# Attention keys and values token-major, gates and last scores in column groups, weights loaded in pairs

### What is the reference?

```python
z = rmsnorm(h, g_pre_mix) @ w_in + b_in
mq, mk, mv, mi, mf, mo, aq, ak, av, ga, gb = split_sections(z)
hm = mlstm_chunkwise(mq, mk, mv, mi, log_sigmoid(mf))          # 8 heads, a gated linear recurrence
ya = headnorm(hm) * mh_norm * sigmoid(mo)
yb = swa_sink_attention(aq, ak, av, sinks)                     # 32 heads of 64, 4 key/value heads, window
y  = (sigmoid(ga) * (ya @ w_a) + sigmoid(gb) * (yb @ w_b)) @ w_out
h  = h + rmsnorm(y, g_post_mix)
h  = h + rmsnorm(conv_ffn(rmsnorm(h, g_pre_ffn), w_up, conv_w, conv_b, w_down), g_post_ffn)
```

### What was edited?

The units come in pairs, two units side by side in each partition's 16 KB row in memory. The ring has 12 unit buffers, as six pairs; the first two units and the last two are loaded singly. A pair is issued when both of its buffers are free, and TensorE waits for the whole pair. For the attention keys and values, the tokens are stationary and all 512 weight columns move, into one bank for each half of the 208 tokens; the keys are then copied out and transposed. The gates and the scores of the last 16 tokens each use four column groups for every fourth of the 16 k tiles, are copied out by ScalarE, and are summed by a fold matmul. The row maxima are multiplied by a mask for each head on VectorE and spread by one matmul with ones, where there were eight small ones. One unit of the `gb` weights is placed ahead of the `v` weights, and `op_a` shares another tile's memory.

```diff
-GATE_ROWS = 40
+GATE_COLS, F_ROW = 32, 32
+GATE_ROWS = F_ROW + M_HEADS
...
-    every += units("ga", *range(4)) + units("gb", 0, 1) + units("wb", *range(4)) + units("v", *range(4)) + units("gb", 2, 3)
+    every += units("ga", *range(4)) + units("gb", 0, 1) + units("wb", *range(4)) + units("gb", 2) + units("v", *range(4)) + units("gb", 3)
...
-RAW = 11
-
-FLIGHT = {u: 5 if u < N - 24 else 4 if u < N - 12 else 3 for u in range(N - 40, N)}
+PAIRS = 6
+RAW = 2 * PAIRS
+assert N % RAW == N % RAW // 2 * 2
+SINGLE = {0: 0, 1: 1, N - 2: 2}
+
+FLIGHT = {pair: 3 if pair < N // 2 - 10 else 2 for pair in range(N // 2 - 20, N // 2)}
...
-SCORE_AT = {LAST["k"] + 2 + i: divmod(i, SCORE_PIECES) for i in range(len(SEQ_PARTS) * SCORE_PIECES)}
-DEN_AT = max(SCORE_AT) + 3
+SCORE_AT = {LAST["k"] + 2 + i: divmod(i, SCORE_PIECES) for i in range(2 * SCORE_PIECES)}
+SHORT_AT = max(SCORE_AT) + 2
+SCORED_AT = {**{u: c for u, (c, piece) in SCORE_AT.items() if piece == SCORE_PIECES - 1}, SHORT_AT + 1: 2}
+DEN_AT = SHORT_AT + 4
...
+    return np.ascontiguousarray(stream.reshape(N // 2, 2, P, UNIT).transpose(0, 2, 1, 3))
...
+        u_heads, m_heads = f_soft, f_neg
+
+        def by_head(v):
+
+            return v[:].rearrange("p (h t) -> p h t", h=M_HEADS)
+
...
+        def full(u):
+
+            if u in SINGLE:
+                return single_full[SINGLE[u]], 16
+            turn, slot = divmod(u // 2, PAIRS)
+            return pair_full[slot], 16 * (turn if slot == 0 else turn + 1)
...
-            def load(u):
-                before = u - RAW
-                if before >= 0:
-
-                    name, b, q_, per = UNITS[before]
-                    if name == "akv":
-                        sp.wait_ge(akv_done, q_ + 1)
-                    elif name == "k":
-                        sp.wait_ge(qw_done, 2 * b + 2)
-                    else:
-                        sp.wait_ge(unit_done, PLAIN_NO[before])
-                if u in FLIGHT:
-                    landed = u - FLIGHT[u]
-                    sp.wait_ge(raw_full[landed % RAW], 16 * (landed // RAW + 1))
-                if u == N - 1:
-                    for piece in range(2):
-                        part_of = slice(piece * UNIT // 2, (piece + 1) * UNIT // 2)
-                        sp.dma_start(raw[:, u % RAW, part_of], w[u][:, part_of]).then_inc(last_full[piece], 16)
-                else:
-                    sp.dma_start(raw[:, u % RAW, :], w[u]).then_inc(raw_full[u % RAW], 16)
-
-            load(0)
+            def free(pair):
+
+                for before in (2 * pair - RAW, 2 * pair - RAW + 1):
+                    if before >= 0:
+                        name, b, q_, per = UNITS[before]
+                        if name == "akv":
+                            sp.wait_ge(akv_done, q_ + 1)
+                        elif name == "k":
+                            sp.wait_ge(qw_done, 2 * b + 2)
+                        else:
+                            sp.wait_ge(unit_done, PLAIN_NO[before])
+                if pair in FLIGHT:
+                    sp.wait_ge(*full(2 * (pair - FLIGHT[pair])))
+
+            def load_pair(pair):
+                free(pair)
+                slot = 2 * (pair % PAIRS)
+                sp.dma_start(raw[:, slot:slot + 2, :], w[pair]).then_inc(pair_full[pair % PAIRS], 16)
+
+            def load_single(u):
+                sp.dma_start(raw[:, u % RAW, :], w[u // 2][:, u % 2, :]).then_inc(single_full[SINGLE[u]], 16)
+
+            load_single(0)
             for n in range(4):
                 sp.dma_start(xn[:, 4 * n:4 * n + 4, :], x_feature_d[:, 4 * n:4 * n + 4, :]).then_inc(x_in[n], 16)
-            for u in range(1, RAW):
-                load(u)
+            load_single(1)
+            for pair in range(1, PAIRS):
+                load_pair(pair)
             sp.wait_ge(ss_done, 1)
             sp.dma_start(x_tok[:], x_token_d[0:2 * P, :].rearrange("(c p) d -> p c d", p=P)).then_inc(x_rows_in, 16)
             sp.dma_start(x_last[:], x_token_d[2 * P:T, :]).then_inc(x_last_in, 16)
-            for u in range(RAW, N):
-                load(u)
+            for pair in range(PAIRS, N // 2 - 1):
+                load_pair(pair)
+            free(N // 2 - 1)
...
+                if u == GATES_AT + 1:
+                    act.wait_ge(gates_done, 1)
+                    nc.scalar.copy(gate_in[:], X[1][:, 0:T]).then_inc(gates_copied, 1)
...
+                if u == SHORT_AT + 1:
+                    act.wait_ge(scores_done, 3)
+                    nc.scalar.copy(score_in[:], X[0][:, 0:HQ]).then_inc(scores_copied, 1)
...
-                    nc.vector.tensor_tensor(m_row[:], b_cum[:], u_max[:], ALU.add).then_inc(rows_ready, 1)
+                    step.did(nc.vector.tensor_tensor(m_row[:], b_cum[:], u_max[:], ALU.add))
+                    dve.wait_ge(sel_ready, 1)
+                    step.did(nc.vector.tensor_tensor(by_head(u_heads), over_tiles(u_max[:, Q0:T], M_HEADS), sel[:], ALU.mult))
+                    step.wait()
+                    nc.vector.tensor_tensor(by_head(m_heads), over_tiles(m_row[:, Q0:T], M_HEADS), sel[:], ALU.mult).then_inc(rows_ready, 1)
...
                 if u == KEYS_AT:
 
                     dve.wait_ge(akv_done, PER)
+                    for c, (k0, n) in enumerate(KEY_PARTS):
+                        nc.vector.tensor_copy(k_tok[0:n, c, :], X[2 + c][0:n, 0:A_KV * DH]).then_inc(kt_ready, 1)
+                        nc.vector.tensor_tensor(v_tok[0:n, c, :], X[2 + c][0:n, A_KV * DH:BLK], b_av[0:n, :], ALU.add).then_inc(v_ready, 1)
+                if u == KEYS_AT + 1:
+                    dve.wait_ge(k_turned, 1)
...
             def attention_weights(u):
 
                 q_ = UNITS[u][2]
-                pe.wait_ge(raw_full[u % RAW], 16 * (u // RAW + 1))
+                pe.wait_ge(*full(u))
                 for kk in range(UK):
                     k = q_ * UK + kk
                     w_k = raw[:, u % RAW, kk * BLK:(kk + 1) * BLK]
-                    for ct in range(2):
-                        nc.tensor.matmul(X[2][:, ct * NK:(ct + 1) * NK], w_k[:, ct * P:(ct + 1) * P], xn[:, k, KEY0:TX],
-                                         start=(k == 0 and ct == 0), stop=(k == KT - 1 and ct == 1))
                     for c, (k0, n) in enumerate(KEY_PARTS):
-                        last = nc.tensor.matmul(X[3][0:n, c * A_KV * DH:(c + 1) * A_KV * DH], xn[:, k, KEY0 + k0:KEY0 + k0 + n],
-                                                w_k[:, 2 * P:2 * P + A_KV * DH], start=(k == 0 and c == 0), stop=(k == KT - 1 and c == 1))
...
-                        last = nc.tensor.matmul(X[1][0:GATE_ROWS, 0:T], w_gate[:, k, :], xn[:, k, 0:T], start=(k == 0), stop=(k == KT - 1))
+                        at = GATE_COLS * (k % 4)
+                        last = nc.tensor.matmul(X[1][at:at + GATE_COLS, 0:T], w_gate[:, k, :], xn[:, k, 0:T], start=(k < 4), stop=(k >= KT - 4))
                     last.then_inc(gates_done, 1)
+                if u == GATES_AT + 1:
+                    pe.wait_ge(gates_copied, 1)
+                    nc.tensor.matmul(X[1][0:M_HEADS, 0:T], fold_four[:, 0:M_HEADS], gate_in[:], start=True, stop=True)
+                    nc.tensor.matmul(X[1][F_ROW:GATE_ROWS, 0:T], fold_four[:, M_HEADS:2 * M_HEADS], gate_in[:], start=True, stop=True).then_inc(gates_folded, 1)
...
-                    for row_, ps in ((u_max, X[0]), (m_row, X[1][:, 32:32 + HQ])):
-                        for head in range(M_HEADS):
-                            nc.tensor.matmul(ps[:, head * NQ:(head + 1) * NQ], sel[:, head, :], row_[:, Q0:T], start=True, stop=True)
+                    for heads, ps in ((u_heads, X[0][:, 0:HQ]), (m_heads, X[1][:, 32:32 + HQ])):
+                        nc.tensor.matmul(ps, ones[0:M_HEADS, :], heads[:], start=True, stop=True)
...
+                if u == KEYS_AT:
+
+                    pe.wait_ge(kt_ready, 2)
+                    pe.wait_ge(v_ready, 2)
+                    for ct in range(2):
+                        for c, (k0, n) in enumerate(KEY_PARTS):
+                            last = nc.tensor.transpose(X[2][:, ct * NK + k0:ct * NK + k0 + n], k_tok[0:n, c, ct * P:(ct + 1) * P], ident[0:n, 0:n])
+                    last.then_inc(k_turned, 1)
...
-                    if c == 2:
-                        pe.wait_ge(probs_ready, 1)
...
+                if u == SHORT_AT:
+                    pe.wait_ge(probs_ready, 1)
+                    for k in range(KT):
+                        at = OWN * (k % 4)
+                        last = nc.tensor.matmul(X[0][at:at + OWN, 0:HQ], xn[:, k, 2 * P:2 * P + OWN], q_w[:, k, :, :].rearrange("p h t -> p (h t)"),
+                                                start=(k < 4), stop=(k >= KT - 4))
+                    last.then_inc(scores_done, 1)
+                if u == SHORT_AT + 1:
+                    pe.wait_ge(scores_copied, 1)
+                    nc.tensor.matmul(X[0][0:OWN, 0:HQ], fold_four[:], score_in[:], start=True, stop=True).then_inc(scores_folded, 1)
```

(45 more changed lines are left out.)

13 lines of the change are left out of this document (6 added, 7 removed).

### Where does the old version spend its time?

How to read it: one execution, slowest core, us unless ns; L and a number is a source line. 1 busy time by engine, 2 the same in 40 slices (tenths; PEclk the granted TensorE clock), 3 DMA queues, 4 the chain that set the end, 5 groups by cost and what they waited for, 6 DMA issues and landing times.

```text
span 915.4 us, 11081 instructions; the slowest of 8 cores (899.0 to 915.4 us)
## 1 busy us (share of the span) xinstructions
PE 734.5 (80%) x3951; PEld 297.0 (32%) x3951; DVE 186.3 (20%) x512; ACT 85.9 (9%) x205; POOL 7.2 (1%) x21
## 2 busy tenths in 40 slices
PE   4889999999999999976776876766766767566665
PEld 2455655554343335522222222222222222011122
DVE  0421042422121112121111322221222222000001
ACT  2010011311011100020000200000000000000000
POOL 1000000000000000000000000000000000000000
PEclk9897888888899999999999799999999999555555
DMA  8999999996699999999999999999999999999995
GB/s 273 344 343 326 349 321 337 344 345 222 231 323 340 347 345 328 345 347 342 325 346 352 338 337 339 347 342 325 352 345 336 332 347 345 339 337 342 350 336 174
DMA packets 42614, 300.58 MB, mean 328 GB/s; under 512 B 4966, under 2 KB 5418, under 8 KB 6578
## 3 DMA queue, kind: packets, MB, share of 16 engines
q1 hardware_dynamic: 41632, 298.88, 95.9%
q10 hardware_dynamic: 930, 0.99, 0.4%
HBM read 299.59 MB, written 0.26 MB: 328 GB/s over the span
## 4 chain that ended last, share of the span: by engine, by line
DMA 50%; PE 45%; DVE 3%; issue 1%; ACT 1%; SPq 0%; POOL 0%; DVEq 0%; POOLq 0%; ACTq 0%
DMA raw<-w 49%; PE ps_acc L939 22%; PE ps_acc L933 3%; PE ps_x L1062 3%; PE ps_x L1082 3%; PE ps_fold L1008 3%; PE ps_x L972 2%; PE ps_x L953 2%; PE ps_x L950 1%; DMA xn<-x_feature 1%; PE ps_x L1025 1%; PE ps_x L1037 1%; PE ps_x L1096 1%; DVE xn L698 1%; PE ps_x L1046 1%
## 5 line engine op out<-in xcount | busy, mean ns | idle before, releaser
L939 PE MATMUL ps_acc<-raw,op_x 128*34 128x512 f32 x1280 | 320.8, 628 | 90.1 <-DMA raw<-w 75.0
L939 PEld LDWEIGHTS ps_acc<-raw,op_x 128*34 128x34 f32 x1280 | 73.2, 115 | 278.1 <-issue 275.9
L687 DVE COPY folded_in<-ps_acc 34x512 f32<-34x512 f32 (+2 forms) x59 | 39.9, 676 | 430.6 <-PE ps_acc L939 330.1
L936 PE MATMUL ps_acc<-raw,g_op 128*32 128x512 f32 x264 | 61.1, 1014 | 34.4 <-DMA raw<-w 34.3
L495 ACT COPY folded_in<-ps_acc 34x512 f32<-34x512 f32 (+2 forms) x59 | 33.3, 565 | 464.1 <-PE ps_acc L939 359.3
L939 PE MATMUL ps_acc<-raw,op_b 128*34 128x512 f32 x256 | 61.3, 610 | 12.5 <-DMA raw<-w 10.0
L1008 PEld LDWEIGHTS ps_fold<-fold_two,folded_in 128*128 128x128 f32 x416 | 52.6, 198 | 44.5 <-issue 44.2
L1008 PE MATMUL ps_fold<-fold_two,folded_in 128*128 128x34 f32 x416 | 58.3, 286 | 4.4 <-DVE folded_in L687 4.4
L939 PE MATMUL ps_acc<-raw,op_a 128*34 128x512 f32 x128 | 32.1, 624 | 13.3 <-DMA raw<-w 10.8
L936 PEld LDWEIGHTS ps_acc<-raw,g_op 128*32 128x32 f32 x264 | 7.4, 137 | 79.8 <-issue 79.6
L939 PEld LDWEIGHTS ps_acc<-raw,op_b 128*34 128x34 f32 x256 | 14.8, 112 | 48.8 <-issue 48.6
(11 more groups left out here) (183 smaller groups left out, 408.0 us busy)
## 6 DMA issues: line engine op xcount, KB each, us to landing
raw<-w SPq DMA_DIRECT2D x279, 1024.0 KB, 24.3
xn<-x_feature SPq DMA_DIRECT2D x4, 640.0 KB, 15.5
x_tok<-x_token SPq DMA_DIRECT2D x1, 2048.0 KB, 31.2
raw<-w SPq DMA_DIRECT2D x2, 512.0 KB, 9.3
w_gate<-w_gate ACTq DMA_DIRECT2D x1, 320.0 KB
x_own<-x_own SPq DMA_DIRECT2D x1, 272.0 KB, 3.6
params<-params ACTq DMA_DIRECT2D x1, 265.0 KB, 3.8
b_av<-b_av ACTq DMA_DIRECT2D x1, 128.0 KB
```

Source lines behind the costliest of these rows:

```text
L687: nc.vector.tensor_copy(folded_in[64:64 + r, n % 2, 0:width], ps_acc[n % 2][64:64 + r, 0:width]).then_inc(evac_down, 1)
L936: last = nc.tensor.matmul(acc[OWN * kk:OWN * (kk + 1), :], g_op[:, k, :], w_k, start=(q_ == 0), stop=(q_ == per - 1))
L939: last = nc.tensor.matmul(acc[64 * half:64 * half + NQ, :], operand[name][:, k, :], w_k, start=(k < 2), stop=(k >= KT - 2))
```

### How long did it take before?

| | before |
|---|---|
| measured, median of 3 runs | 913.92 us (913.09 to 945.01) |
| profiled execution: its time, span of its slowest core | 916.9 us, 915.4 us |
| spans and mean granted TensorE clock, core 0 / core 3 / core 4 | 899.4 us, 0.922 / 915.4 us, 0.879 / 912.8 us, 0.893 |
| TensorE busy; VectorE busy; ScalarE busy | 734.5 us (80%); 186.3 us (20%); 85.9 us (9%) |
| moved by DMA, mean rate over the span | 300.58 MB, 328 GB/s |
| rate in most slices after 300 us | 325 to 352 GB/s |
| L1046, row maxima of `u_max`: 16 matmul records | 1.9 us busy |
| L936, down projection in four column groups, 128x512: 264 records, mean 1014 ns | 61.1 us busy |
| weight transfers: 279 of 1 MB, from issue to landing | 24.3 us median |

### What was predicted before the run?

After the first loads the weight stream bounds the kernel, except where TensorE falls behind and no buffer comes free. TensorE's 11.3 us plus 3.1 us of lead remove 14.4 of 15 us: 913.9 - 13.5 = 900.5 us; predicted 900, range 892 to 908.

### Did it help?

New time over old: 0.9963, so close to no change.

| | before | changed |
|---|---|---|
| measured, median (lowest to highest), 12 runs each | 913.94 us (912.46 to 945.01) | 910.45 us (906.24 to 936.33) |
| ratio, 95% interval | | 0.9963 (0.9950 to 0.9977) |
| profiled execution: time, slowest core's span | 916.9 us, 915.4 us | 909.54 us, 908.0 us |
| TensorE busy, mean DMA rate on that core | 734.5 us, 328 GB/s | 720.8 us, 331 GB/s |

The change makes the kernel 0.4% faster, 3.5 us, where 13.9 us were forecast. A few executions of most kernels have a pair of cores whose clock is under 0.84 on average over the whole span; they are in the medians, but left aside wherever cores are compared.

The account below looks back on a forecast made before the run.

Parts of the forecast that it names:

- the weight stream's stall between 210 and 250 us: Slowest core, stream at 202 and 226 GB/s with TensorE busy: 8.2 + 6.7 = 15 us lost, 14.4 of it to go.
- the slow cores end like core 0: At the kernel's end: with the stall gone, slow cores finish at the stream's limit, 900.5 us.
- the 11.3 us that were expected from TensorE: Sum of savings on gates, last 16 scores and maxima, less the transposes' cost, taken off TensorE before 250 us.
- 913.9 - 13.5: Final subtraction: the median time of before less the expected gain, giving 900.5 us.
- 4.7 us from the gates: Gates, 9.8 us before: four column groups take about 4 us; 4.7 us saved with copy back and fold.
- 4.5 from the last scores: Scores of the last 16 tokens, 9.2 us before: four column groups save 4.5 us.
- 3.6 from the maxima: Row maxima, 3.4 + 1.9 us before: become four wide records and save 3.6 us.
- a loss of 1.5 on keys and values: Keys and values, 15.9 + 18.6 us: 1,024 columns for 928, half the instructions, come out even; transposes cost 1.5 us.
- What it takes off TensorE before 250 us: Claim that the change is worth the TensorE work saved before 250 us, 11.3 us, plus buffer.
- Waiting for whole pairs should take little of it back: Weight ring: waiting for both units of a pair costs little of the twelfth unit's 3.1 us.
- The twelfth buffer: Weight ring: a twelfth unit gives 1 MB of lead, worth 3.1 us.
- Should leave the rate at 342 GB/s: Weight stream: doubling rows from 8 to 16 KB leaves the rate unchanged; one per cent either way is 9 us.

### Why was the prediction wrong?

The forecast was 900 us, 13.9 us under before; measured were 910.45 us, 3.5 us under it. It expected the weight stream's stall between 210 and 250 us to go, by 14.4 of its 15 us, and the slow cores to end like the fast ones, at 900.5 us.

**The main cause.** In every profile taken, the stall that the change was to remove is there only on cores that are at a granted clock of 0.81 in that stretch, and the forecast took its whole size off the median of many executions. In the first comparison the changed kernel's profiled execution had no core at 0.81 and no stall (338 to 344 GB/s on all cores from 210 to 250 us), and it took 909.54 us all the same. So the step "the slow cores end like core 0", 899.4 us, failed: without any stall these cores ended at 900.7 to 908.0 us.

What the stall and the change are worth was seen when both kernels were timed beside each other later, with the spans of all cores. A pair of cores is called late here when it ends over 5 us after the median core, and its lag is how far behind it ends. Before took 906.5 us when no pair was late and 920.9 us when one was (25 of 42 executions); all 33 late pairs had a mean clock under 0.895, as a stretch at 0.81 leaves it, and of the 135 others only four; the changed kernel took 902.9 us and 912.4 us (6 of 11). Where no core is late, nothing of the 11.3 us that were expected from TensorE exists: with the gates, the last scores and the maxima as changed, but single units and the old keys and values, the time was 914.1 us, and before took 914.2 us on that chip. There the change gains 3.6 us, by its faster stream only; the first comparison's 3.5 us is of that size. That the sign of the forecast came out right is owed to a term that it put at nothing.

**The bottleneck and the stall's size: right for one execution, wrong as a premise.** The stall of 15 us was read correctly from the profiled execution, with four of its cores at 0.81. Its time, 916.9 us, is not among the twelve timed ones of before, and lies above all but two of them (912.46 to 915.18 us without those two). Its fast cores ended at 899.0 to 900.6 us, under the changed kernel's median core of 904.8 us in the timed executions, while on another chip the change brought the median core down. So profile and times do not fit together, and 913.9 - 13.5 took a stall from one and a time from the other.

**TensorE's savings: the right sign, and larger than reckoned.** Expected were 4.7 us from the gates, 4.5 from the last scores, 3.6 from the maxima, and a loss of 1.5 on keys and values, 11.3 us together. The profiled core at 0.81 showed the gates at 2.0 us plus 1.2 for folding (before 9.8), the scores at 2.4 plus 0.6 and a wait of 1.2 (9.2), the maxima at 2.3 with 0.9 more of waiting (5.3), and keys and values at 32.5 plus 0.6 for the transposes (34.5): 6.6 + 5.0 + 2.1 + 1.4 = 15.1 us. A four-group record cost 0.06 to 0.08 us and not the 0.12 reckoned. That price came from the down projection, whose records took 1061 ns at the median and 589 at the least: most of it ran at a clock of 0.50, and the gates here at 1.00.

**"What it takes off TensorE before 250 us": this step failed.** A saving counts against the stall only while TensorE is behind. Gates and maxima lie at 41 to 65 us, and up to 75 us the changed kernel's TensorE waited 15.8 us for weights, before 10.8: 5.0 us of the saving became waiting.

**The wait for the turned keys: left out.** The keys now go from PSUM to SBUF, back through TensorE and out again before TensorE may use the bank that they held for the next weights. TensorE waits 2.8 us for them (0.7 before), and in this wait the clock goes from 0.81 to 0.50 (1.2 GHz) for some 7 us; 4 us at 0.50 instead of 0.81 are 1.5 us of work lost, and the matmuls save but 1.4. With the old keys and values put back alone, the pairs marked by the low clock lagged 4.5 to 8.2 us (four pairs, and two not at all), against 9.9 to 14.7 us in the change (six pairs, and one not at all). That is more than the 3.6 us of added wait and slower clock, and why is open. The sum is open too: 15.1 us saved less 5.0 of waiting for weights and these 3.6 leaves 6.5, but the lag of the pairs at 0.81 fell by 2.5 us only, from 15.1 to 12.6.

**"Waiting for whole pairs should take little of it back": this step failed.** The twelfth buffer, forecast at 3.1 us, is worth 2.3 us as a single unit (12.4 us of lag fell to 10.1), and nothing that shows in six pairs (15.1 us of lag, 16.1 with the pairs alone). In pairs a transfer starts only when two buffers are free, so the ring leads by ten to twelve units. With the change's work on TensorE, single units left 7.0 us of lag in the only two late pairs seen, and pairs 12.6 (six pairs of cores at 0.81). With single units and the old keys together no pair was late in ten executions. The one profiled pair at 0.81 had its full clock back at 192 us, before the stall begins, so it does not show that these two parts hold what is left of the stall; the ten executions make it likely.

**"Should leave the rate at 342 GB/s": this step failed too, the other way.** Put into the old kernel alone, the pairs moved a typical core's end from 903.8 to 897.0 us; undone in the change, they moved it from 897.9 to 904.2. From 300 to 820 us the stream ran at 342 GB/s with them and at 339 without. Whether it is the row of 16 KB or the transfer of 2 MB was not separated. In the two profiles of the first comparison this does not show (340 GB/s in both).

**The end of the stream: left out.** Where the limit falls from three pairs in flight to two, near 830 us, the DMA share went down to 0.08 on the slowest core, 4.4 us in all; some cores lost nearly nothing, so the cores end further apart. With the last 40 units issued singly there was no hole, and executions without a late pair took 901.0 us instead of 902.9: about 1.9 us of the faster stream, from few executions. In the first comparison it may have cost more, for there the cores ended in the order of their holes.

**What stays open.** No spans core by core exist for before in the first comparison, so it is not shown whether its runs had cores at 0.81. The narrow range of ten of them (912.46 to 915.18 us) looks like that of the executions without a late pair on the two chips timed later (905.6 to 909.7, 913.0 to 916.1 us), and so does the gain; that is an inference. The typical core's end also depends on the chip: 903.8 and 911.0 us for the same kernel on two of them. If the median core of before stood at 911 us in the first comparison, its profile, with fast cores at 899 to 901 us, and with it the floor of the forecast, may have come from another chip; the record does not say.

### What carries over to other kernels?

Before a stall in one profile is turned into microseconds, compare its cores and its clock with the timed runs: a stall that exists only on cores at a lower granted clock is worth its size only in the executions that have them. Count a saving only from the point where the engine has fallen behind. Take the price of a record from rows at the clock at which it will run. A ring refilled in pairs leads by up to one unit less than its buffers say, so pay for larger transfers with buffers, and step the limit in flight down in units near the end. Price a transpose inserted into a dense stretch by its wait and by what the clock does after it, not by its matmuls.

### What did the runs show of the hardware?

- The granted clock of 0.81 came on two cores at a time (0 and 1, 2 and 3, 4 and 5, or 6 and 7), other pairs of the same die staying near 1.00 (before, from 70 to 190 us: 0.80 on cores 2 and 3, 0.98 and 0.97 on cores 0 and 1). The Trainium skill, in "TensorE: Matmul & The Clock Gate", Part 1: The HAM clock gate, describes a current limiter that takes a whole die to 13/16 of the clock. The traces agree with the level (0.81) and not with the die.
- In the profiles such a stretch lasted 160 to 163 us: 80 to 242 us on core 3 of before, where TensorE stayed busy without a gap from 205 to 250 us, 74 to 236 us with the change, 30 to 192 us with single units and old keys, and 404 to 566 us on a pair of the change with single units, which ended with the rest.
- After 2.8 us without work TensorE's clock was 0.50 (1.2 GHz) from about 117 to 124 us, and came back to 0.81, not to 1.00, on a core that had been at 0.81. A core at 1.00 went to 0.50 after a like wait of 3.0 us and came back to 1.00.
- With three pairs and then two in flight, the 16 DMA engines ran out of work at different times: share 0.56, 0.44, 0.08 and 0.73 in four stretches of 2 us, while the issuing queue waited from 819.8 to 832.2 us for one pair to land. The Trainium skill, in "DMA: Bandwidth & Descriptors", Why a DMA increments its semaphore by 16 and not by 1, says that the engines of one transfer finish independently and only the full count means that the data has landed. The trace agrees: from 830 to 832 us over half of the engines' time was idle, though a whole pair, 2 MB, had been issued behind the one awaited.
- Pairs of units in 16 KB rows raised the rate by about 1% with all engines at a busy share of 1.00 either way (339 to 342 GB/s): a full busy share was no sign that the rate could not rise.
